# Delta rule: level masks applied to X, complete products for T and U, mask work split anew between the engines

## The edit

Every level's product now takes the whole A (minus the identity, as `ah`) and the mask is applied to X on its way out of PSUM, on VectorE; the masks hold the diagonal, so that the products U X and X U give the complete T and U, which ScalarE copies. The passes against the identity that added the old T or U, and the residual's transpose, are gone; U is also computed at the sixth level. The masks are rewritten ("turned") once at the start. The difference of the decay exponents moves to GpSimd, the minimum stays on VectorE as one instruction for a half. The last U's copy moves from VectorE to ScalarE, and the clearing of the state from VectorE to GpSimd. The inversion is eighteen sub-steps deep where it was nineteen, with leads of 18 and 25, and on TensorE and VectorE the state recurrence is placed behind the first (oldest) inversion of a sub-step. `of4` is a view of a bank as four lanes, `spread` repeats a mask for two lanes. Core of the diff:

```diff
-DEPTH = 19
-LEAD = (19, 26)
+DEPTH = 18
+LEAD = (18, 25)
...
-K_A, K_FIRST, K_TURN, K_LEVEL, K_ATT, K_NEXT, K_NEXT_EXP, K_LOW, K_R, K_U = 0, 2, 4, 5, 7, 11, 12, 15, 17, 18
+K_A, K_FIRST, K_TURN, K_LEVEL, K_LOW, K_ATT, K_DIFF, K_NEXT, K_NEXT_EXP, K_R, K_U = 0, 2, 3, 4, 6, 7, 10, 11, 12, 16, 17
...
+        def turn_masks(e, lo, hi, done):
+
+            n = hi - lo
+            e.tensor_tensor(level_mask[:, lo:hi, 1:], base[:, 1:].unsqueeze(1).broadcast_to([P, n, LEVELS - 1, P]), level_mask[:, lo:hi, 1:],
+                            ALU.subtract).then_inc(done, 1)
+            e.tensor_tensor(level_mask[:, lo:hi, 0], level_mask[:, lo:hi, 0], sh.ident.unsqueeze(1).broadcast_to([P, n, P]),
+                            ALU.subtract).then_inc(done, 1)
...
-            def level(rnd, half, l):
+            def unit(rnd, half):
                 n = len(lanes(rnd, half))
-                s = mask_set(rnd, half)
-                if l == 0:
...
-                    wait_earlier(e, x_ps, rnd, half, 7, 6)
-                elif l == 2:
-                    e.wait_ge(u1_ok[half], rnd + 1)
-                elif l > 2:
-                    e.wait_ge(x_ps[half], 7 * rnd + l - 2)
-                if l == 2 and own(rnd):
+                if (rnd, half) == (1, 1):
...
+                    turn_masks(e, 2, 7, turned_rest)
+                e.wait_ge(at_ok[half], rnd + 1)
+                if own(rnd):
+                    strict_a(rnd, half)
...
-                e.tensor_tensor(by_two(am[place_of(rnd, half)][:, l % 2], n), by_two(at[place_of(rnd, half)], n), spread(level_mask[:, s:s + n // 2, l, :]),
-                                ALU.mult).then_inc(am_ok[half], 1)
+                e.tensor_tensor(at[place_of(rnd, half)][:, 0:n], at[place_of(rnd, half)][:, 0:n], sh.ident.unsqueeze(1).broadcast_to([P, n, P]),
+                                ALU.subtract).then_inc(unit_ok[half], 1)
...
+            def differences(rnd, half):
...
+                e.wait_ge(rb_in[place_of(rnd, half)], rows_loaded(rnd, half))
...
+                got = lanes(rnd, half)
+                for x in range(0, len(got), 2):
+                    hd, d, c = got[x]
+                    g = column(rnd, hd, d)
+                    of = sh.gcol[:, c:c + 2, g:g + 1] if got[x + 1][2] != c else sh.gcol[:, c, g:g + 2].unsqueeze(2)
+                    y = e.tensor_tensor(dec[place_of(rnd, half)][:, x:x + 2], rbt[place_of(rnd, half)][:, x:x + 2], of.broadcast_to([P, 2, P]), ALU.subtract)
+                y.then_inc(diff_ok[half], 1)
...
             def invert(rnd, half, k):
                 if k == K_A:
-                    level(rnd, half, 0)
-                    level(rnd, half, 1)
-                if k == K_FIRST:
-                    if own(rnd):
-                        strict_a(rnd, half)
-                    level(rnd, half, 2)
-                if k in range(K_LEVEL + 1, K_LEVEL + 9, 2):
-                    level(rnd, half, (k - K_LEVEL - 1) // 2 + 3)
+                    unit(rnd, half)
                 if k == K_LOW:
                     low_a(rnd, half)
+                if k == K_DIFF and rnd + 1 < ROUNDS:
+                    differences(rnd + 1, half)
...
+                    if own(rnd) and i == STEP_AT[1] + 1 and 0 <= rnd < ROUNDS - 1:
+
+                        e.wait_ge(qs_ps, 2 * pair(rnd) + 2)
+                        e.wait_ge(end_ok, (SLOTS + 1) * (pair(rnd) + 1))
+                        e.memset(st[:], 0.0).then_inc(st_ok, 1)
+
+            for half in (1, 0):
+                differences(0, half)
...
             def level_x(rnd, half, l):
-                e.wait_ge(am_ok[half], 7 * rnd + l + 1)
+                if l == 1:
...
                 e.wait_ge(tt_ok[half], 7 * rnd + l)
                 n = len(lanes(rnd, half))
                 for x in range(n):
-                    mm = e.matmul(of4(ps_x[place_of(rnd, half)])[:, x:wide(x, n)], am[place_of(rnd, half)][:, l % 2, x], tt[place_of(rnd, half)][:, x:wide(x, n)], start=True, stop=True)
+                    mm = e.matmul(of4(ps_x[place_of(rnd, half)])[:, x:wide(x, n)], ah[place_of(rnd, half)][:, x], tt[place_of(rnd, half)][:, x:wide(x, n)], start=True, stop=True)
                 mm.then_inc(x_ps[half], 1)
...
             def level_t(rnd, half, l):
...
                 mm.then_inc(t_ps[half], 1)
-                if l < LEVELS - 1:
-                    add_identity_product(ps_u[place_of(rnd, half)], 0, ut[place_of(rnd, half)], n)
-                    for x in range(n):
-                        mm = e.matmul(q(ps_u[place_of(rnd, half)], x), xs[place_of(rnd, half)][:, x], ut[place_of(rnd, half)][:, x], start=False, stop=(x == n - 1))
-                    mm.then_inc(u_ps[half], 1)
+                for x in range(n):
+                    mm = e.matmul(q(ps_u[place_of(rnd, half)], x), xs[place_of(rnd, half)][:, x], ut[place_of(rnd, half)][:, x], start=True, stop=True)
+                mm.then_inc(u_ps[half], 1)
...
             def newton_r(rnd, half):
...
                 n = len(lanes(rnd, half))
                 e.wait_ge(tt_ok[half], 7 * rnd + 7)
-                e.wait_ge(ut_ok[half], 6 * rnd + 5)
+                e.wait_ge(al_ok[half], rnd + 1)
                 for x in range(n):
-                    tr = e.matmul(of4(ps_u[place_of(rnd, half)])[:, x:wide(x, n)], tt[place_of(rnd, half)][:, x], sh.ident_r[:, 0:wide(x, n) - x], start=True, stop=True)
-                tr.then_inc(u_ps[half], 1)
-                e.wait_ge(ah_ok[half], rnd + 1)
-                e.wait_ge(al_ok[half], rnd + 1)
-                e.matmul(ps_x[place_of(rnd, half)][:, 0:n * P], sh.ident_r[:, 0], sh.ident_r[:, 0].unsqueeze(1).broadcast_to([P, n, P]), start=True, stop=False)
-                add_identity_product(ps_x[place_of(rnd, half)], 1, tt[place_of(rnd, half)], n, first=False)
-                for x in range(n):
-                    e.matmul(q(ps_x[place_of(rnd, half)], x), ah[place_of(rnd, half)][:, x], tt[place_of(rnd, half)][:, x], start=False, stop=False)
-                    mm = e.matmul(q(ps_x[place_of(rnd, half)], x), al[place_of(rnd, half)][:, x], tt[place_of(rnd, half)][:, x], start=False, stop=(x == n - 1))
+                    e.matmul(q(ps_x[place_of(rnd, half)], x), ah[place_of(rnd, half)][:, x], tt[place_of(rnd, half)][:, x], start=True, stop=False)
+                    mm = e.matmul(q(ps_x[place_of(rnd, half)], x), al[place_of(rnd, half)][:, x], tt[place_of(rnd, half)][:, x], start=False, stop=True)
                 mm.then_inc(x_ps[half], 1)
...
             def newton_u(rnd, half):
...
                 e.wait_ge(xs_ok[half], 7 * rnd + 7)
                 e.wait_ge(ut_ok[half], 6 * rnd + 6)
-                add_identity_product(ps_x[place_of(rnd, half)], 0, ut[place_of(rnd, half)], n)
                 for x in range(n):
-                    mm = e.matmul(q(ps_x[place_of(rnd, half)], x), xs[place_of(rnd, half)][:, x], ut[place_of(rnd, half)][:, x], start=False, stop=(x == n - 1))
+                    mm = e.matmul(q(ps_x[place_of(rnd, half)], x), xs[place_of(rnd, half)][:, x], ut[place_of(rnd, half)][:, x], start=True, stop=True)
                 mm.then_inc(uf_ps[half], 1)
...
             def window(rnd):
                 for i in range(SUBSTEPS):
-                    for inverted, half, k in inversions(rnd, i):
+                    first, others = inversions(rnd, i)[:1], inversions(rnd, i)[1:]
+                    for inverted, half, k in first:
                         invert(inverted, half, k)
                     if rnd >= 0:
                         for part, does in ((0, state_products), (1, solve), (2, new_state)):
                             j = step_part(i, part)
                             if j is not None and j < len(steps(rnd)):
                                 does(rnd, j)
+                    for inverted, half, k in others:
+                        invert(inverted, half, k)
...
             def exponents(rnd, half):
...
-                e.wait_ge(rb_in[place_of(rnd, half)], rows_loaded(rnd, half))
+                if rnd == 0:
+                    e.wait_ge(first_off, 16)
                 if rnd == 1:
                     e.wait_ge(off_in, 32)
-                got = lanes(rnd, half)
-                for x, (hd, d, c) in enumerate(got):
-                    g = column(rnd, hd, d)
-                    mask = x // 2 if own(rnd) else 2 + mask_set(rnd, half) + x // 2
-                    y = e.scalar_tensor_tensor(out=dec[place_of(rnd, half)][:, x], in0=rbt[place_of(rnd, half)][:, x], scalar=sh.gcol[:, c, g:g + 1],
-                                               in1=off[:, mask], op0=ALU.subtract, op1=ALU.min)
-                y.then_inc(dd_ok[half], 1)
+                n = len(lanes(rnd, half))
+                mask = 0 if own(rnd) else 2 + mask_set(rnd, half)
+                e.wait_ge(diff_ok[half], rnd + 1)
+                e.tensor_tensor(by_two(dec[place_of(rnd, half)], n), by_two(dec[place_of(rnd, half)], n), spread(off[:, mask:mask + n // 2]),
```

(146 more changed lines are left out.)

2 lines of the change are left out of this document (removed).

## The program it belongs to

```python
decay = jnp.exp(jnp.where(incl, g[..., :, None] - g[..., None, :], -jnp.inf))
k_beta = k * beta[..., None]
lower = jnp.where(strict, jnp.einsum('...ik,...jk->...ij', k_beta, k) * decay, 0.0)
t_inv = lax.linalg.triangular_solve(eye + lower, jnp.broadcast_to(eye, lower.shape),
                                    left_side=True, lower=True, unit_diagonal=True)
w = t_inv @ (k_beta * jnp.exp(g)[..., None])
u = t_inv @ (v * beta[..., None])
attn = jnp.where(incl, jnp.einsum('...ik,...jk->...ij', q, k) * decay, 0.0)
def step(state, xs):
    v_new = uc - wc @ state
    out = (qc * jnp.exp(gc)[..., None]) @ state + ac @ v_new
    state = state * jnp.exp(g_last)[..., None] + einsum(kc * jnp.exp(g_last - gc)[..., None], v_new)
```

## Baseline

| | us |
|---|---|
| three runs | 1721.86, 1724.19, 1735.19; median 1724.19 |
| profiled execution: its own time | 1721.02 |
| its span in the trace (slowest core) | 1719.2 |
| spans of the 8 cores | 1703.5 to 1719.2 |

### Its profile

One profiled execution on the slowest core, in us unless ns is written; L12 is line 12 of the kernel. 1 busy time (PEld: TensorE's weight loads), 2 busy tenths in 40 slices (PEclk: granted clock), 3 DMA queues, 4 the chain that ended last, 5 costly groups with the idle time before them and its releaser, 6 DMA issues. The chain is left out here.

```text
span 1719.2 us, 26231 instructions; the slowest of 8 cores (1703.5 to 1719.2 us)
## 1 busy us (share of the span) xinstructions
PE 1457.5 (85%) x9996; PEld 1326.3 (77%) x9996; DVE 1143.7 (67%) x2025; ACT 901.5 (52%) x1498; POOL 352.7 (21%) x383
## 2 busy tenths in 40 slices
PE   2569999999599999814988988988988859699997
PEld 1269999999598888604888888888888759588885
DVE  2727777777448898854687667758776546676664
ACT  4415555554459889843555555555555444732222
POOL 0000000000000000004576555656655400000000
PEclk9789999999799999957999989999998979899999
DMA  8234445443332223015300030022020076167873
GB/s 253 101 113 131 166 153 154 156 166 125 119 96 77 68 84 95 16 28 169 123 14 16 14 117 17 13 68 69 10 50 2 1 220 205 53 206 249 246 250 116
DMA packets 70763, 186.00 MB, mean 108 GB/s; under 512 B 12576, under 2 KB 35760, under 8 KB 67440
## 3 DMA queue, kind: packets, MB, share of 16 engines
q1 hardware_dynamic: 59744, 158.00, 29.7%
q10 hardware_dynamic: 10896, 26.33, 4.2%
HBM read 162.72 MB, written 21.58 MB: 107 GB/s over the span
## 5 line engine op out<-in xcount | busy, mean ns | idle before, releaser
L1458 POOL TENSOR_TENSOR d_am<-d_at,d_level 128x512 fp32r<-128x512 f32 (+1 forms) x224 | 253.7, 1149 | 553.5 <-DVE d_at L1701 450.5
L456 PE MATMUL p_ps_d<-u_hi,p_w_hi 128*128 128x396 f32 (+3 forms) x672 | 208.8, 311 | 32.7 <-DVE p_w_lo L323 32.7
L456 PE MATMUL p_ps_d<-u_hi,p_w_lo 128*128 128x396 f32 (+3 forms) x672 | 207.0, 308 | 0.0
L456 PE MATMUL p_ps_d<-u_lo,p_w_hi 128*128 128x396 f32 (+3 forms) x672 | 206.3, 307 | 0.0
L1892 ACT ACTIVATE d_ut<-d_ps_u 128x512 fp32r<-128x512 f32 (+1 forms) x192 | 109.3, 571 | 151.3 <-PE d_ps_u L1571 118.7
L1716 DVE TENSOR_TENSOR d_tt<-d_tt,d_ps_x 128x512 fp32r<-128x512 f32 (+1 forms) x192 | 121.1, 648 | 95.5 <-PE d_ps_x L1566 95.4
L1887 ACT ACTIVATE d_xs<-d_ps_x 128x512 fp32r<-128x512 f32 x224 | 121.8, 571 | 96.0 <-PE d_ps_x L1554 60.5
L999 PE MATMUL l_ps_d<-u_hi,l_w_hi 128*128 128x256 f32 (+3 forms) x448 | 141.5, 316 | 13.1 <-DVE l_w_lo L323 13.1
L456 PEld LDWEIGHTS p_ps_d<-u_hi,p_w_hi 128*128 128x128 f32 x672 | 126.9, 189 | 33.1 <-DVE p_w_lo L323 32.8
L999 PE MATMUL l_ps_d<-u_hi,l_w_lo 128*128 128x256 f32 (+3 forms) x448 | 135.7, 303 | 0.0
L999 PE MATMUL l_ps_d<-u_lo,l_w_hi 128*128 128x256 f32 (+3 forms) x448 | 135.1, 302 | 0.0
(11 more groups left out here) (315 smaller groups left out, 3663.2 us busy)
## 6 DMA issues: line engine op xcount, KB each, us to landing
m_raw<-in_w_up SPq DMA_DIRECT2D x43, 512.0 KB, 5.7
p_raw<-in_w_in SPq DMA_DIRECT2D x32, 512.0 KB, 3.9
p_ada_w<-in_w_ada SPq DMA_DIRECT2D x16, 1024.0 KB, 5.7
l_raw<-in_w_in SPq DMA_DIRECT2D x32, 512.0 KB, 3.9
merge_raw<-in_w_up SPq DMA_DIRECT2D x21, 512.0 KB, 5.7
m_raw<-in_w_down SPq DMA_DIRECT2D x20, 512.0 KB, 4.6
a_ada_w<-in_w_ada SPq DMA_DIRECT2D x8, 1024.0 KB, 16.7
d_rbt<-decay_scratch SPq DMA_DIRECT2D x60, 128.0 KB, 4.1
```

The costliest lines, as they stand in the source:

```text
L456: mm = e.matmul(ps_d[no % 3][:, 0:width], wt[:, slot, k, :], u[:, k, c0:c0 + width], start=(i == 0), stop=(i == 3 * KT - 1))
L1458: e.tensor_tensor(by_two(am[place_of(rnd, half)][:, l % 2], n), by_two(at[place_of(rnd, half)], n), spread(level_mask[:, s:s + n // 2, l, :]),
```

## A guess before measuring

The prediction took TensorE, with holes, to set the pace in the sixteen rounds. From 1724 us it took 68 for the passes and added 8 for turning the masks: 1664 us, 1635 to 1698 in 8 of 10 cases.

## On the chip

New time over old: 0.9597, so faster.

| | before | after |
|---|---|---|
| first comparison, median us | 1723.38 | 1671.10 |
| ratio, interval | | 0.9597 [0.9473, 0.9722] |
| second comparison, at another time, median us | 1723.67 | 1646.39 |
| ratio, interval | | 0.9545 [0.9507, 0.9583] |
| profiled execution, own time | 1721.02 | 1646.21 |

The change is faster by 4 to 4.5%, 52 and 77 us in the two comparisons. The predicted 1664 us lies between the two medians, 1646 and 1671, and 18 us above the steadier one. The whole gain lies in the rounds: the stretch from the first to the last copy of the last U (L1731 before, L1917 after) is 78.5 us shorter, and the spans are 76.1 us shorter; core by core it is 74 to 82 us. (Medians take in every execution, ratios leave out those in which the cores of one die ran longer at a lower clock; that is why 1671 and 0.9597 don't match to the digit.)

A forecast was written before the change was run, and what follows sets the result against it.

The forecast's parts named there:

- TensorE sets the pace, so its time in the passes is the gain, 256 times 0.28 us, 68 us: In the sixteen rounds, removing 256 identity passes of 0.28 us each frees 72 us of TensorE, about 68 with narrower halves.
- The masks leave GpSimd for VectorE; the holes stay about as they are: In the rounds, level masks (1210 ns each) replace VectorE's adds of T (681 ns); TensorE's holes stay about 4 us a round.
- VectorE ends 4 us a round lighter through the exponents: In each round, eight exponent instructions of 761 ns less two passes lighten VectorE some 4 us, closing some TensorE holes.
- Two copies behind one another on ScalarE keep the holes open: In the T sub-steps, two ScalarE copies (598 ns each) delay T and U up to 0.6 us, keeping holes about unchanged.
- The turning of the masks costs 8 us on the path: Some 10 us on GpSimd before the second round, a few on VectorE before the first; 8 us counted on the path.
- The other side at 1730 us: Rival: the mask and copy chain sets each sub-step pair, TensorE's freed time becomes waits, about 1730 us; no separate chance given.

## Review

### Why the prediction was right in its number and wrong in its reasons

**The main cause.** The change gained 4.5% (1723.67 to 1646.39 us in the steadier comparison), all of it in the rounds of the delta rule, where the stretch from the first to the last copy of the last U fell from 544.5 to 466.0 us. The largest part that could be isolated in the kernel before is GpSimd's: with five of its seven level masks reduced to one column and all else left, the stretch fell by 31 us and the kernel came to 1689.93 us. Without the 256 passes against the identity, and with the masks left, it fell by 13 us, and the kernel came to 1714.11. Without both it fell by 56 us, so the two are coupled: 12 us come only when both are gone. The last 22 us (488.3 to 466.0) belong to the rest of the change: complete products for T and U with both copies on ScalarE, the residual's low part of A made earlier, and the new place of the state work. These were not taken apart. There TensorE issues as many matmuls in less busy time, 424 against 443 us at a granted clock of 0.98 against 0.95, with 4 us less of holes.

**"TensorE sets the pace, so its time in the passes is the gain, 256 times 0.28 us, 68 us."** This is the step that failed, and twice. First the price: 0.28 us is the distance from a pass to the next product at one place in the trace, but with all 256 passes put back into the changed kernel TensorE's busy time rose by 43 us, 0.17 us for each. Second the claim that all of it is gained: issue time taken out of an engine with holes is gained only if what it waits for comes earlier as well. With the passes taken out of the kernel before, TensorE reached its waits sooner and stood longer (its holes, the time in which it isn't busy, went from 62 to 75 us). The wait that grew most is that of the products of X for the add of T, from 9.6 to 17.9 us between 830 and 1290 us; at one such place VectorE's exponent instructions, a state update and a copy stand in front of the add. At the same time the granted clock fell from 0.97 to 0.92, so that what was left ran longer: 26 us less busy, 13 us of gain. By the Trainium skill, "TensorE: Matmul & The Clock Gate", "What's actually happening", the clock is gated between 1.2 and 2.4 GHz by how busy the array has been recently. These two traces agree in direction, 0.92 where the holes are 75 of 531 us and 0.97 where they are 62 of 544. But the share of holes does not order the other runs: 0.96 with 75 of 518, and 0.95 with 46 of 488. So what lowered the clock here stays open. Even in the finished kernel, passes of the same size put back cost 38 us, not 68.

**"The masks leave GpSimd for VectorE; the holes stay about as they are."** The move was costed as an exchange on VectorE alone (mask for add, 681 ns) and as an unloading of an engine off the path. But GpSimd's masks lengthened VectorE's work: the exponent instructions went from 772 to 344 ns when only the masks were taken away, and VectorE's busy time fell by 57 us with none of its instructions gone. The add of T, which reads PSUM, did not change (681 and 683 ns). The Trainium skill says in "SBUF — State Buffer", "SBUF: two separate sides", that GpSimd and VectorE take turns on a shared pair of SBUF ports, which a VectorE op holds when it has two SBUF inputs, and that whichever starts first has it for its whole instruction. The traces agree: of a core's 120 exponent instructions some 50 last less than 0.4 us, and 49 or 50 last 1.0 to 1.3 us, each of them ending just after a GpSimd pass of about that length. GpSimd held TensorE up directly as well: the wait for the low part of A, 8.5 us between 830 and 1290 us, is gone without the masks. In the changed kernel the holes went from 62 to 42 us, about the 18 us by which the predicted gain of 60 fell short. The hint was in the trace of before: one instruction of 128x128 at 761 ns beside others of that shape at 341 to 344, though these read PSUM.

**"VectorE ends 4 us a round lighter through the exponents."** The weight was right (69 us over the stretch, 4.3 a round), the cause not: 57 of the 69 came in the kernel before with the masks alone, and with the exponents put back as four VectorE instructions in the changed kernel the stretch was 467.4 us, within 1 us. They were dear mainly because GpSimd was busy beside them. With them back on VectorE, one took 7.5 us at the start beside GpSimd's turning of the masks, and that cost about 7 us ahead of the stretch.

**"Two copies behind one another on ScalarE keep the holes open."** ScalarE is no limit (292 of 466 us busy), and TensorE's waits for its copy of T come to 3.5 us. What the new arrangement did need is the order: with the state work back behind all inversions the changed kernel's stretch grew by 14 us, a part that the prediction did not price. In the kernel before without passes and masks the new order cost 29 us, so it is worth something only together with the new arrangement. Why was not isolated; the trace names a new wait there, 24.9 us of TensorE for ScalarE's new values.

**"The turning of the masks costs 8 us on the path."** Its size was right (9.3 us on GpSimd), its place was not: on the core looked at, GpSimd was done before the A that it needs next had come. From the first product of the delta rule to the first copy of the last U the changed kernel takes 2.8 to 3.6 us longer than the kernel before (means of the eight cores, two profiles). VectorE's four instructions that prepare the first masks take 3.1 us in that time, so they are the likely cause; this was not tested alone. 8 became about 3.

**"The other side at 1730 us"** did not come: the mask's chain is waited for often (57 times) but never longer than 1.2 us.

So the number was right by luck. The predicted gain of 60 us came near the 77 measured through two errors of opposite sign: 68 us stood for passes that were worth 13 to 25 in the kernel before and 38 in the changed one, and nothing stood for the relief from GpSimd's masks (31 to 43 us) and for the rest of the change (22 us).

### What to carry to other kernels

An instruction that takes twice as long as others of its shape on the same engine may be paying for its neighbour: look at what ran beside it and whether it ends with it, and price an engine off the path also by what it does to the others. Before crediting matmuls taken out, ask what TensorE does next; if it waits, part of the time becomes holes, and here part was lost again in the clock. Look also at what lies outside the yardstick: the exponents put back cost 1 us in the stretch and 7 ahead of it. And take each part alone out of the kernel before as well as putting it back into the kernel after: the two answers (13 and 38 us for the same passes) show how far the worth of a coupled part depends on the rest.

### What the runs showed of the hardware

- A fp32 VectorE instruction with both tensor inputs in SBUF, 128x128, took 344 ns with five of GpSimd's seven masks gone and 772 ns with them. The 772 is a mean of mostly two kinds: some 50 of 120 took less than 0.4 us, 49 or 50 took 1.0 to 1.3 us and ended just after a GpSimd pass. Beside one GpSimd instruction of 7.5 us such an instruction took 7.5 us. The add of T and the mask on X, 128x512 with one input in PSUM, took 680 to 684 ns under every load.
- With 256 matmuls taken out of the kernel before, the granted clock of the stretch went from 0.97 to 0.92, and with them taken out beside the masks from 0.98 to 0.95 (two chips); with 256 more in the changed kernel it went from 0.98 to 0.995 (means of eight cores). The share of holes alone does not tell the clock: 75 of 531 us went with 0.92, 75 of 518 with 0.96.
- A GpSimd subtraction of 128x3840 bf16 took 7.93 us, about 2.1 ns for each of the 3840 elements of a partition, against 2.5 for the 512 of a fp32 pass (1280 ns).
